# Hybrid streaming encoder step: a reordered first pass, and convolved rows normalised in channel layout through DRAM

**Trace summary.** The page is one execution under the profiler, slowest core; times in us unless marked ns, Lnnn a source line. Parts: engine busy times, 40 slices in busy tenths (PEclk is TensorE's granted clock), DMA queues, the critical chain, the costliest instruction groups (busy, mean ns, idle before and its releaser), DMA issues.

```text
span 3370.1 us, 51872 instructions; the slowest of 8 cores (3364.1 to 3370.1 us)
## 1 busy us (share of the span) xinstructions
PE 3319.6 (99%) x17102; PEld 1578.8 (47%) x17102; DVE 2479.1 (74%) x4040; ACT 1020.6 (30%) x1665; POOL 266.0 (8%) x378
## 2 busy tenths in 40 slices
PE   6999999999999999999999999999999999999999
PEld 3545444444444444444444444444444444444454
DVE  6566777677877778777677877777877777877752
ACT  3331332413323142332413333242332414333131
POOL 1000101001010000101001010100101001010100
PEclk9999999999999999999999999999999999999999
DMA  8999898677585776758676675777758677674655
GB/s 191 212 207 184 222 250 187 212 165 237 153 214 194 158 236 149 228 176 184 214 163 227 159 213 200 152 232 156 234 170 184 211 161 228 159 212 153 155 189 118
DMA packets 124483, 644.74 MB, mean 191 GB/s; under 512 B 14400, under 2 KB 15680, under 8 KB 76352
## 3 DMA queue, kind: packets, MB, share of 16 engines
q1 hardware_dynamic: 80592, 484.66, 43.9%
q0 software_dynamic: 43056, 155.73, 27.4%
q10 hardware_dynamic: 576, 1.05, 0.1%
HBM read 706.10 MB, written 59.01 MB: 227 GB/s over the span
## 4 chain that ended last, share of the span: by engine, by line
PE 95%; DVE 2%; DMA 1%; issue 1%; ACT 1%; POOL 0%; DVEq 0%; ACTq 0%; SPq 0%; POOLq 0%
PE ps L565 57%; PE ps L887 18%; PE ps L841 6%; PE ps L819 3%; PE ps L824 3%; PE ps L591 3%; PE ps L720 2%; PE ps L658 1%; PE ps L669 1%; DMA ring<-wts 0%; PE ps L648 0%; DMA rsb<-rsd 0%; PE ps L610 0%; PE ps L633 0%; PE ps L738 0%
## 5 line engine op out<-in xcount | busy, mean ns | idle before, releaser
L565 PE MATMUL ps<-hT,ring 128*128 128x512 bf16 (+1 forms) x9488 | 1977.2, 370 | 9.3 <-DVE hT L1262 4.8
L565 PEld LDWEIGHTS ps<-hT,ring 128*128 128x128 bf16 x9488 | 902.4, 98 | 1052.8 <-issue 18.0
L1164 DVE SCALAR_TENSOR_TENSOR acc<-gl,vcol,acc 128x512 f32<-128x512 bf16 x1769 | 1214.1, 749 | 0.0
L887 PE MATMUL ps<-ring,RR 128*128 128x512 bf16 x2772 | 600.9, 379 | 0.0
L1111 ACT ACTIVATE sgt<-ps 128x512 bf16<-128x512 f32 (+1 forms) x374 | 214.6, 578 | 824.3 <-PE ps L565 763.5
L887 PEld LDWEIGHTS ps<-ring,RR 128*128 128x128 bf16 x2772 | 271.1, 98 | 327.0 <-issue 0.4
L1466 DVE TENSOR_TENSOR RR<-ps,sgt 128x512 bf16<-128x512 f32 (+1 forms) x374 | 249.8, 668 | 184.4 <-PE ps L565 144.0
L898 ACT ACTIVATE RR<-ps,vcol 128x512 bf16<-128x512 f32 (+1 forms) x340 | 222.7, 670 | 237.4 <-PE ps L565 235.5
L1538 POOL DMA_DIRECT2D ring<-wts x126 | 92.2, 732 | 2280.9 <-PE ps L565 1988.3
L950 ACT ACTIVATE junk<-xa 128x1024 bf16<-128x1024 f32 x61 | 64.2, 1053 | 551.6 <-DVE xa L1492 551.6
L841 PE MATMUL ps<-ring,hT 128*128 128x512 bf16 x1040 | 227.6, 379 | 0.5 <-DVE hT L1433 0.5
(11 more groups left out here) (139 smaller groups left out, 1927.3 us busy)
## 6 DMA issues: line engine op xcount, KB each, us to landing
ring<-wscr SPq DMA_DIRECT2D x336, 1024.0 KB, 6.2
ring<-wts POOLq DMA_DIRECT2D x94, 1024.0 KB, 13.1
xa<-xp SPq DMA_DIRECT2D x64, 512.0 KB, 10.7
xT<-xt SPq DMA_DIRECT2D x15, 2048.0 KB, 15.3
yp<-xa POOLq DMA_DIRECT2D x60, 512.0 KB, 5.9
xst<-xp SPq DMA_DIRECT2D x58, 512.0 KB, 9.4
ring<-wts POOLq DMA_DIRECT2D x32, 768.0 KB, 11.5
wscr<-ring SPq DMA_DIRECT2D x23, 1024.0 KB, 11.8
```

Source lines behind the costliest of these rows:

```text
L565: ins = pe.matmul(psf(b, width(m)), lhsT=W[:, kc, w0:w0 + 128], rhs=h[:, kc, cols(m)], start=(kc == 0), stop=(kc == 7))
L887: ins = pe.matmul(psf(b), lhsT=RR[:, j, tcol(m, i)], rhs=W[:, kk, :], start=(j == 0), stop=(j == NJ - 1))
L1164: dve.scalar_tensor_tensor(out=dst, in0=src, scalar=w, in1=a, op0=ALU.mult, op1=ALU.add).then_inc(sig, 1)
```

**Old kernel.**

- timed runs, us: 3687.05, 3406.67, 3990.47 (median 3687.05)
- profiled execution, its own time: 3371.6 us
- its span, slowest core (core 5): 3370.1 us
- spans of the cores: 3364.1 to 3370.1 us
- TensorE busy: 3319.6 us, 99%
- VectorE busy: 2479.1 us, 74%
- ScalarE busy: 1020.6 us, 30%
- DMA: mean 191 GB/s
- granted TensorE clock, mean: 0.996

**Reference program.**

```python
h = rmsnorm(x, g_mix)
z = h @ w_in + b_in            # a_lin 512, a_gate 512, u 512, v 512, g_a 1024, g_b 1024
glu = a_lin * sigmoid(a_gate)
yc  = depthwise_causal(concat(conv_hist, glu), w_dw, b_dw)       # 31 taps, 512 channels
y_a = silu(layernorm(yc, ln_a_g, ln_a_b)) @ w_a_out + b_a_out
vn  = layernorm(v, ln_v_g, ln_v_b)
y_b = (u * spatial_gating(vn, w_s, b_s)) @ w_b_out               # chunks of 128 frames
x = x + (sigmoid(g_a) * y_a + sigmoid(g_b) * y_b) @ w_o
h2 = rmsnorm(x, g_ffn)
gu = h2 @ w_ffn_in
x = x + (silu(gu[..., :2816]) * gu[..., 2816:]) @ w_ffn_out
y = rmsnorm(x, g_final)
```

**Change tried.** In passes 1 to 14 ("MID") only the first transpose stays, for the statistics; its place moves from behind the first half of gb to ahead of the last quarter of ga, and the tap schedule on VectorE is moved so that the convolution is complete by then. GpSimd makes the root and the shift of each frame. They go to DRAM and come back spread over the 128 partitions, VectorE multiplies and subtracts on the rows in channel layout, and ScalarE applies silu to them. The transposes back and the ScalarE normalisation are left out there.

In pass 0 the prompt's sum of squares is reduced to one column per 128 frames, the roots are made on these narrow tiles, put on a diagonal and spread by a matmul with ones. The sample's squares, gates and inputs come behind the prompt's. TensorE runs matmuls on the identity ahead of the work ("warm"). The roots of pass 1 are spread in the same manner in place of DRAM. At the end of pass 0 the sample's wo and transposes are interleaved differently. Of the weights, b_out and wo1 are now written back in pass 0 and not in pass 1.

```diff
@@ -303,12 +316,15 @@
         def after_wo(t):
             seq = []
             T2 = tiles(t)
-            if t + 1 < NIT:
+            if t == 0:
+                V = tiles(1)
+                seq += [("hT2", 0, 0), ("wo", S, 0), ("wo", S, 1), ("hT2", 0, 1), ("v", *V[0]),
+                        ("hT2", 0, 2), ("v", *V[1]), ("hT2", 0, 3), ("v", *V[2]), ("v", *V[3])]
+            elif t + 1 < NIT:
                 V = tiles(t + 1)
                 for j in range(4):
                     seq.append(("v", *V[j]))
                     seq.append(("hT2", *T2[j]))
-                seq += [("hT2", *x) for x in T2[4:]]
...
+        order = [("rs0", 0, 0), ("rsm", 0, 0)]
+        order += [("gate", 0, i) for i in range(4)]
+        order += [("rs0", S, 0)]
+        order += [("lin", 0, i) for i in range(4)]
+        order += [("gate", S, i) for i in range(4)]
+        order += [("lin", S, i) for i in range(4)]
         order += [("v", m, i) for m, i in tiles(0)]
         order += [("u", m, i) for i in range(4) for m in ITERS[0]]
-        order += [("cv", 0, cc) for cc in DG] + [("cv", S, 0)]
+        order += [("cv", 0, 1), ("cv", 0, 2), ("rs1", 1, 0), ("cv", 0, 3), ("cv", S, 0)]
         order += [("gate", 1, i) for i in range(4)]
         order += [("lin", 1, i) for i in range(4)]
         for t in range(NIT):
             M = ITERS[t]
             more = t + 1 < NIT
-            order += [("ga", m, i) for i in range(8 if more else 6) for m in M]
+            order += [("ga", m, i) for i in range(8 if t == 0 else 6) for m in M]
+            if t > 0:
+                order += yt_keys(t) + [("ga", t, i) for i in (6, 7)]
...
-                order += [("gb", m, i) for i in range(4) for m in M]
-                order += yt_keys(t)
-                order += [("gb", m, i) for m in M for i in range(4, 8)]
+                order += [("gb", t, i) for i in range(8)]
...
@@ -402,6 +421,12 @@
             if g < 8:
                 return None
             key = order[g - 8]
+            if key[0] == "rsm":
+                return s_h, h_value(0, 7)
+            if key[0] == "yt" and key[1] in MID:
+                return s_sty, tcnt(key[1], 2 * key[2] + 1)
+            if key[0] == "yt" and key[1] == LAST:
+                return ev_["yt"], 3 + key[2] + 1
             return ev_[key[0]], CNT[key]
 
         def psf(b, n=512):
@@ -447,7 +472,7 @@
         for g, (t, name) in enumerate(LOADS):
             FIRST_OF.setdefault(name, g)
         LATE_FRONT = ("ga1", "gb1", )
-        LATE_MID = ("b_out", "wo1", )
+        LATE_MID = ()
         LATE_FFN = ("fi1", "fi4", "fi7", )
         LATE = LATE_FRONT + LATE_MID + LATE_FFN
         OUT_NAMES = ["fo%d%d" % (h, q) for h in range(2) for q in range(3)]
...
+            def warm(n):
+                for _ in range(n):
+                    pe.matmul(psf(7, 128), lhsT=ident_b[:], rhs=ident_b[:], start=True, stop=True)
+
             pe.wait_ge(c_mem, 6)
+            pe.wait_ge(c_idb, 1)
+            pe.wait_ge(s_add0, 2)
+            warm(40)
             pe.wait_ge(s_add0, 7)
-            for m in ITERS[0]:
-                b = take_bank("rs0", m, 0)
-                pe.matmul(psf(b, width(m)), lhsT=ones_f[:], rhs=sum0[:, cols(m)], start=True,
-                          stop=True).then_inc(pe_["rs0"], 1)
+            b = take_bank("rs0", 0, 0)
+            for i in range(4):
+                ins = pe.matmul(ps[:, b, i:i + 1], lhsT=sum0[:, i * 128:(i + 1) * 128],
+                                rhs=ones_f[:, 0:1], start=True, stop=True, skip_group_check=True)
+            ins.then_inc(pe_["rs0"], 1)
+            warm(24)
+            pe.wait_ge(s_rsm0, 1)
+            b = take_bank("rsm", 0, 0)
+            pe.matmul(psf(b), lhsT=ones_f[:], rhs=rsb[:, 0:512], start=True,
+                      stop=True).then_inc(pe_["rsm"], 1)
+            warm(12)
             W = weights(-1, "a_gate")
             banks = [take_bank("gate", 0, i) for i in range(4)]
             for kc in range(8):
@@ -739,9 +778,17 @@
                                     rhs=hT[0][:, kc, 0:TP], start=(kc == 0), stop=(kc == 7))
                     if kc == 7:
                         ins.then_inc(pe_["gate"], 1)
+            pe.wait_ge(s_adds, 7)
+            b = take_bank("rs0", S, 0)
+            pe.matmul(psf(b, 128), lhsT=ones_f[:], rhs=sum0[:, cols(S)], start=True,
+                      stop=True).then_inc(pe_["rs0"], 1)
+            Wl = weights(-1, "a_lin")
+            for i in range(4):
+                project("lin", 0, i, Wl, i * 128)
...
+                if cc == 2:
+                    pe.wait_ge(s_rsm1, 1)
+                    b = take_bank("rs1", 1, 0)
+                    pe.matmul(psf(b), lhsT=ones_f[:], rhs=rsb[:, 0:512], start=True,
+                              stop=True).then_inc(pe_["rs1"], 1)
             pe.wait_ge(ev_["lin"], cnt("lin", S, 3))
             b = take_bank("cv", S, 0)
             for j, cc in enumerate(DG):
...
@@ -795,12 +847,10 @@
                         project("gb", S, i, W, (i - 4) * 128)
                 elif more:
                     gb_groups(t, 0)
-                    conv_rows(t)
                     gb_groups(t, 1)
                     gate_groups(t + 1, range(3))
                     spatial(t)
                     gate_groups(t + 1, range(3, 4))
-                    conv_channels(t)
                     lin_groups(t + 1)
                 else:
                     gb_groups(t, 0)
@@ -810,7 +860,10 @@
 
                 Wa = weights(t, "a_out")
                 Wb = weights(t, "b_out")
-                pe.wait_ge(ev_["sa"], CNT[sa_keys(t)[-1]])
+                if t in MID:
+                    pe.wait_ge(s_ys, 4 * t)
+                else:
+                    pe.wait_ge(ev_["sa"], CNT[sa_keys(t)[-1]])
...
+            def row_silu(t):
+                for cc in range(4):
+                    act.wait_ge(s_yn, 4 * (t - 1) + cc + 1)
+                    act.activation(out=sa[:, cc, 0:TP], in_=ycsb[:, cc, 0:TP], func=AF.Silu,
+                                   scale=col("ln_a_g", cc), bias=col("ln_a_b", cc)).then_inc(s_ys, 1)
 
...
+                    if k >= 4:
+                        act.wait_ge(s_adds, max(1, k - 4))
+                    act.activation(out=sq0[k % 4][:, 512:640], in_=xts_sb[:, k, :],
+                                   func=AF.Square).then_inc(s_sqs, 1)
+
             act.activation(out=se[:, 0, 4:5], in_=epst[:], func=AF.Sqrt)
             for k in range(8):
                 act.wait_ge(d_x0[k // 2], 16)
-                if k == 0:
-                    act.wait_ge(d_xts, 16)
-                if k >= 2:
-                    act.wait_ge(s_add0, max(1, k - 2))
-                act.activation(out=sq0[:, k % 2, 0:512], in_=xT[:, k, :],
+                if k >= 4:
+                    act.wait_ge(s_add0, max(1, k - 4))
+                act.activation(out=sq0[k % 4][:, 0:512], in_=xT[:, k, :],
                                func=AF.Square).then_inc(s_sq0, 1)
-                act.activation(out=sq0[:, k % 2, 512:640], in_=xts_sb[:, k, :],
-                               func=AF.Square).then_inc(s_sq0, 1)
+            act.wait_ge(d_xts, 16)
+            sample_squares(range(1))
+            act.wait_ge(pe_["rs0"], cnt("rs0", 0, 0))
+            act.activation(out=se[:, 1, 0:4], in_=psf(bank("rs0", 0, 0), 4), func=AF.Sqrt,
+                           scale=1.0, bias=epsd[:]).then_inc(ev_["rs0"], 1)
+            sample_squares(range(1, 8))
+            act.wait_ge(pe_["rs0"], cnt("rs0", S, 0))
+            act.activation(out=rsb[:, 512:640], in_=psf(bank("rs0", S, 0), 128),
+                           func=AF.Sqrt, scale=1.0, bias=epsd[:]).then_inc(ev_["rs0"], 1)
             act.dma_start(out=bvin[:], in_=b_v.partition_broadcast(128)).then_inc(d_bvin, 16)
             act.dma_start(out=gvb, in_=ln_v_g.partition_broadcast(128)).then_inc(d_row, 16)
             act.dma_start(out=bvb, in_=ln_v_b.partition_broadcast(128)).then_inc(d_row, 16)
...
+                    act.activation(out=rsb[:, 0:512], in_=psf(bank("rs1", 1, 0)),
+                                   func=AF.Copy).then_inc(ev_["rs1"], 1)
             act.wait_ge(pe_["cv"], 4)
             for j, cc in enumerate(DG):
                 ins = act.activation(out=ycsb[:, cc, TP:640],
...
                         gb_sigmoid(t, c)
-                    conv_norm(t)
                     gate_sigmoids(t + 1, range(4))
-                    conv_silu(t)
+                    row_silu(t)
                     u_rows(t + 1)
                 elif t > 0:
                     gb_sigmoid(t, 0)
...
+            def conv_scale(t):
+                dve.wait_ge(d_csb, 16 * t)
+                tok = lambda a: a.rearrange("p (i q) -> p i q", q=128)
+                root, shift = [csb[:, c, :].rearrange("p (q i) -> p i q", i=4) for c in range(2)]
+                for cc in range(5):
+                    if cc < 4:
+                        dve.tensor_tensor(out=tok(acc[:, cc, 0:TP]), in0=tok(ycsb[:, cc, 0:TP]),
```

(186 more changed lines are left out.)

62 lines of the change are left out of this document (38 added, 24 removed).

**Outcome.** Run time went up by 0.89%.

The changed kernel is slower: the ratio of its time to that of the kernel before is 1.0089, 95% interval 1.0068 to 1.0110. The median of 21 timed executions is 3419.87 us against 3375.09 us. Some executions of either kernel were disturbed by a lower clock on one die; the medians contain them and the ratio leaves them out, and the 14 others of the changed kernel lie between 3379.68 and 3428.3 us, with a median of 3402.3 us. The profiled execution took 3425.25 us, near the upper end of these.

A forecast was written before the change was run, and what follows sets the result against it. TensorE was taken to bound the kernel. From 3371.6 us, 12.6 us for transposes in 14 middle passes and 14 us net for pass 0 were subtracted, giving 3345 us, 8 times in 10 between 3318 and 3408 us.

The forecast's parts named there:

- What bounds the kernel: Middle passes: TensorE never pauses, 205 us busy in 205 us; only work taken off it or a new wait moves the end.
- a transpose taken off it: Middle passes: the transposes back cost TensorE 0.90 us a pass; leaving them out in 14 passes gives 12.6 us.
- Pass 0: First pass: some 12 us of later waits and about 5 us of slow matmuls go, less costs; net about 14 us.
- the gates: Pass 0: they start about 5 us earlier, with the sample off the front and the 512-column reciprocal off the chain.
- some 8 us of costs: Pass 0: two f32 spreads, near 2 us each, and earlier demand for weights, giving back about 4 us.
- The trips through DRAM: Middle passes: roots and shifts go to DRAM and back, roots done near 1593, both trips landed near 1604.
- the rival: Middle passes: trips over 18 us make gating late, merge waits some 5 us in 14 passes, about 3410 us; no separate chance.
- The roots: Middle passes: first transpose comes 10 us earlier, about 1586; statistics and roots are done near 1593.
- The eight VectorE operations: Middle passes: with ScalarE's normalisation, some 6 us a pass at about 0.7 us each, off the path.

**Why the prediction was wrong.**

The prediction was 3345 us with 3318 to 3408 us as its range, which is 0.8% faster than the profiled execution before. The measured kernel was 0.9% slower (ratio 1.0089); the median of all its executions is 3419.87 us.

**Main cause.** In each of the 14 middle passes VectorE, which works in order, waits for the roots and shifts to come back from DRAM before it empties the spatial gating's banks. The trips are slow because four output stores of 512 KB are put on the DMA engines 0.3 us behind the first of them. The number that shows it: with the stores held until the spread had landed, and nothing else changed, the time fell from 1.0089 to 0.9923 of the kernel before, and TensorE's waits behind the gating product in the slowest core from 63.0 to 2.4 us. A second cause adds to it, the slow VectorE operations below, which sit on the same path.

**What bounds the kernel** was right: TensorE ran 205 us in 205 us, so a transpose taken off it is gained, and a pause that reaches it is lost. With the waits out of the way the gain appears. The kernel with the stores held back took 3348.0 us and the kernel with pass 0 alone changed 3359.0 us, 11 us apart, where 14 times 0.90 us, 12.6 us, was forecast.

**Pass 0**, forecast at 14 us: the sum was right, one of its steps was not. With the middle passes put back to the old route the ratio is 0.9960 (0.9941 to 0.9980), about 13.5 us. But the gates, forecast to start 5 us earlier, did not: they started at 27.33 us in the slowest core of the changed kernel and at 25.41 us in that of the kernel with pass 0 alone changed, against 25.39 us before. From the gates to pass 1, in the profiled core, TensorE's idle time fell by 9.7 us (12 us forecast) and its busy time by 8.3 us, costs included, where 5 us less and some 8 us of costs were forecast. The granted clock from 98.6 to 340 us rose from 0.96 to 0.99. With the 1.9 us that the gates started later this makes the 16.1 us by which pass 1 begins earlier there. That the sum fits is in part luck.

**The trips through DRAM** are the step that failed. The prediction had both landed 11 us after the roots ("roots are done near 1593, both trips through DRAM near 1604"), and gave no row for it; its rows of the kernel before said 10.5 and 6.7 us for half the bytes, 17.2 us together, and it used them only for the rival. In the slowest core VectorE started on the factors 16.1 us after the roots were sent (median of 14 passes; 12.4 to 18.9 us). In the kernel with the stores held back the same median is 10.2 us, the size that was forecast. So the forecast had left out what the change itself puts beside the trips: GpSimd makes the roots and then issues 2 MB of stores in one go. The roots too left a little later than forecast, 18.5 us into the pass and not 17.

**The eight VectorE operations** are a term that was mis-sized, and it counts too. They were forecast at 0.7 us each, 6 us a pass. They took 1.08 us each and 7.9 us a pass, because they read the factors four f32 apart. With the factors read in one run, and nothing else changed, they took 0.68 us each and 4.8 us a pass; the trips stayed slow, but TensorE's waits behind the gating product fell from 33.6 to 7.9 us in the mean of the cores, and the profiled execution took 3373.62 us, level with the 3371.6 us of the kernel before. By themselves the slow operations cost nothing: with factors that were there all the time TensorE did not wait on the gating product, and the profiled execution took 3344.89 us. Trips and operations stand one behind the other ahead of the gating and share one stretch of room there. A loss against the kernel before showed only with both slow. What the operations are worth as a ratio is not measured, as one execution is all there is.

**The rival** in the prediction was the right mechanism: trips over 18 us, gating late, 5 us a pass, 3410 us (70 us on 3345 us would be 3415 us). It was given too little weight, as the range ended at 3408 us. Its condition was also put too far out: a median of 16.1 us already cost 4.5 us of waits a pass, as VectorE's own steps were 2 us longer than forecast.

**Size.** 69.4 us more in 14 passes of the slowest core are 5.0 us a pass; with the 0.9 us of transposes saved, the new cost is 5.9 us. The waits are 63.0 us of it, 4.5 us a pass. The rest, near 1.4 us a pass, goes with matmuls behind a pause that ran in part at the lower of the two levels of the clock, 1.2 and not 2.4 GHz: in the pass read, eight took 3.40 us in place of 1.89 us, with a mean granted clock of 0.66. The same shows in the busy time of TensorE, 3328.9 us against 3306.8 us with the stores held back, for the same 16964 instructions.

**Why the slowest core matters.** In the profiled execution the pair of trips took 16.1 us in the median in core 1, where TensorE waited 63.0 us, and 11.7 us in core 7, which waited 16.9 us and was faster than any core before. A wait on transfers is paid at the price of the unluckiest core; a mean over cores would have shown a loss of only 15 us (3382.3 us against 3367.3 us). Why the cores differ is not shown.

The page "DMA: Bandwidth & Descriptors" of the Trainium skill, section "Issuing engines are not separate DMA queues", says that transfers started by different engines run on the same 16 DMA engines and interleave. By that rule stores from GpSimd can delay a spread that SyncE issued, and the traces agree: the spread took 11.1 us with the stores beside it and 7.1 us with them behind it. The page "SBUF — State Buffer" of the Trainium skill, section "Door 1: The DMA port swizzle", says that consecutive accesses to one 16-byte line go at full bandwidth and that each access that crosses to a new line pays a penalty. Factors four f32 apart lie 16 bytes apart, so each read is on a new line, and the measured 1.08 us, against 0.68 us in one run, agree.

**What to carry to other kernels.**

When a value is sent through DRAM, price the trip with the transfers that the same change puts beside it, and from rows under load, and not as if the DMA engines were idle; then hold bulk stores that nobody waits for behind the small transfer that somebody does. Add up all that stands ahead of the first thing that the bottleneck needs, transfers and operations together: here either of the two alone showed no loss against the kernel before, and both together did. An engine that works in order makes everything queued behind such a wait late, so look for who needs the next thing on it and how much room there is. A kernel whose bottleneck is busy 99% of the time loses all that goes past this room, and on eight cores it pays for the slowest.

**What the runs showed of the hardware.**

- With one operand, the factor, read four f32 apart, a 128x512 VectorE multiply or subtract took 1.08 us, against 0.68 us with it read in one run.
- In core 1 a 4 KB store to DRAM took 4.5 us to land beside 2 MB of stores and 2.8 us without them (medians of 14); a read that brings the same 4 KB to each of the 128 partitions, 512 KB in all, took 11.1 and 7.1 us.
- A pause of 4.58 us on TensorE was followed by eight matmuls of 512 columns in 3.40 us, and pauses near 1.3 us by matmuls at their usual distance.
- The same program's transfers landed at different speeds on the cores of a chip: medians of 8.2 to 11.7 us for this spread in one execution.
